# Loading the next pass's input into temporary tiles ahead of time, and storing the output from another DMA queue

**Trace summary.** One profiled execution on the slowest core, in us unless ns is written; L12 is line 12 of the kernel. 1 busy time (PEld: TensorE's weight loads), 2 busy tenths in 40 slices (PEclk: granted clock), 3 DMA queues, 4 the chain that ended last, 5 costly groups with the idle time before them and its releaser, 6 DMA issues.

```text
span 1777.1 us, 18380 instructions; the slowest of 8 cores (1760.5 to 1777.1 us)
## 1 busy us (share of the span) xinstructions
PE 1464.7 (82%) x6448; PEld 645.9 (36%) x6448; DVE 631.8 (36%) x1058; ACT 558.7 (31%) x920; POOL 86.9 (5%) x97
## 2 busy tenths in 40 slices
PE   4648899999658799999646488999996588999996
PEld 2213334444223344444332133344442133344443
DVE  2557342110554432110515573521105633521105
ACT  3551631212422631212225526311124226312122
POOL 1000000000000000000000000000000000000000
PEclk8769999999769899999767699899998789999998
DMA  9331828554722527538530137274273124161722
GB/s 196 45 35 16 105 28 103 57 66 56 95 24 31 65 30 90 63 34 106 119 119 1 25 47 99 32 107 57 34 100 61 24 42 70 24 103 24 98 33 95
DMA packets 125897, 113.61 MB, mean 64 GB/s; under 512 B 2160, under 2 KB 121200, under 8 KB 125808
## 3 DMA queue, kind: packets, MB, share of 16 engines
q0 software_dynamic: 120624, 95.03, 41.4%
q1 hardware_dynamic: 5184, 17.40, 3.0%
HBM read 199.07 MB, written 8.39 MB: 117 GB/s over the span
## 4 chain that ended last, share of the span: by engine, by line
PE 69%; DVE 13%; ACT 8%; issue 5%; DMA 4%; DVEq 0%; SPq 0%; ACTq 0%
PE psb L441 64%; PE psb L459 3%; DMA BIG<-x 3%; DVE BIG L472 2%; DVE tmp L642 2%; ACT sq L456 2%; DMA wring<-w_down 2%; DVE BIG L511 1%; DVE H L513 1%; DVE tmp L674 1%; PE psb L858 1%; PE psb L881 1%; DVE tmp L754 1%; ACT rstd L449 1%; ACT tmp L666 1%
## 5 line engine op out<-in xcount | busy, mean ns | idle before, releaser
L441 PE MATMUL psb<-BIG,wring 128*128 128x512 bf16 x3712 | 854.0, 391 | 27.7 <-DVE BIG L472 11.4
L441 PEld LDWEIGHTS psb<-BIG,wring 128*128 128x128 bf16 x3712 | 370.0, 100 | 502.8 <-issue 94.9
L441 PE MATMUL psb<-A,wring 128*128 128x512 bf16 x1920 | 442.0, 384 | 5.7 <-DMA wring<-w_down 5.7
L570 DVE TENSOR_TENSOR A<-A,psb 128x512 bf16<-128x512 bf16 x176 | 120.9, 687 | 439.5 <-PE psb L441 439.3
L441 PEld LDWEIGHTS psb<-A,wring 128*128 128x128 bf16 x1920 | 189.6, 99 | 237.3 <-issue 17.7
L559 ACT ACTIVATE A<-psb 128x512 bf16<-128x512 f32 x176 | 104.6, 597 | 431.8 <-PE psb L441 431.3
L511 DVE TENSOR_TENSOR BIG<-BIG,rstd 128x512 f32<-128x512 f32 x128 | 87.6, 684 | 342.8 <-ACT rstd L451 342.8
L456 ACT ACTIVATE sq<-psb 128x512 bf16<-128x512 f32 x128 | 76.3, 596 | 339.4 <-PE psb L441 339.4
L459 PE MATMUL psb<-sq,ONES 128*128 128x512 bf16 x256 | 100.7, 420 | 80.6 <-ACT sq L456 78.2
L472 DVE SCALAR_TENSOR_TENSOR BIG<-H,VEC,rstd 128x512 bf16<-128x512 f32 x128 | 86.2, 745 | 100.1 <-ACT rstd L451 100.1
L456 ACT ACTIVATE sq<-H 128x512 bf16<-128x512 f32 x128 | 76.7, 625 | 83.9 <-DVE H L513 77.5
(11 more groups left out here) (88 smaller groups left out, 617.0 us busy)
## 6 DMA issues: line engine op xcount, KB each, us to landing
wring<-w_down POOLq DMA_DIRECT2D x16, 1408.0 KB, 14.9
wring<-w_gate POOLq DMA_DIRECT2D x20, 1024.0 KB, 11.8
wring<-w_up POOLq DMA_DIRECT2D x20, 1024.0 KB, 11.8
wring<-e_w_in POOLq DMA_DIRECT2D x10, 1024.0 KB, 26.3
BIG<-x SPq DMA_DIRECT2D x16, 512.0 KB, 8.6
out<-BIG SPq DMA_DIRECT2D x16, 512.0 KB, 3.0
wring<-o_w_in POOLq DMA_DIRECT2D x6, 1024.0 KB, 12.0
wring<-e_w_out POOLq DMA_DIRECT2D x4, 1024.0 KB, 11.5
```

What stands on the lines that cost most here:

```text
L441: op("pe", lambda e, i=i: e.matmul(ps_ap, lhsT=lhs[i], rhs=rhs[i], start=(i == 0), stop=(i == n - 1)), reads=[lhs[i], rhs[i]], writes=[ps_ap])
L570: op("dve", lambda e, ps=ps, hc=hc: e.tensor_tensor(out=A[:, hc, tk], in0=A[:, hc, tk], in1=ps[:], op=ALU.mult), reads=[A[:, hc, tk], ps[: ...
```

**Starting point.**

| | before |
|---|---|
| median of 3 runs | 1775.4 us (1774.44 to 2008.64) |
| profiled execution, its own time | 1778.63 us |
| its span, slowest core | 1777.1 us (cores 1760.5 to 1777.1) |
| PE / DVE / ACT busy | 82% / 36% / 31% |
| share of the chain that ended last | PE 69%, DVE 13%, ACT 8%, issue 5%, DMA 4% |
| of it, waiting for loads of x (`DMA BIG<-x`) | 3% |
| loads of x | 16 of 512 KB, median 8.6 us from issue to landing |
| stores of the output | 16 of 512 KB, median 3.0 us |

**Computes.**

```python
D_MODEL = 1024; BATCH = 8; SEQ = 2048; DEPTH = 2; FFN_HIDDEN = 2816

def swiglu(h, w_gate, w_up, w_down):
    return (jax.nn.silu(h @ w_gate) * (h @ w_up)) @ w_down

def reference(x, ...):
    h = x
    for layer in range(DEPTH):
        hn = rms_norm(h, norm_mix_pre[layer])
        # layer 0: input projection, RG-LRU scan and short convolution, output projection
        # layer 1: input projection, pooling and spatial gating, output projection
        m = even_mixer(hn, ...) if layer % 2 == 0 else odd_mixer(hn, ...)
        h = h + rms_norm(m, norm_mix_post[layer])
        f = swiglu(rms_norm(h, norm_ffn_pre[layer]), w_gate[layer], w_up[layer], w_down[layer])
        h = h + rms_norm(f, norm_ffn_post[layer])
    return h
```

**Modification.** All loads of a pass are issued together, each block as two DMAs of 256 KB into the 16 temporary tiles `TMP`, which the mixers use. In the first pass that is at the start; for the second pass it stands in program order ahead of the down projection of the last FFN of the first pass, on SP, which has nothing else to issue by then. The stores move from SP to POOL. The interleaving between the passes is gone: the pending norm comes first, then the eight stores through the upper staging buffers, then the eight load transposes of the next pass.

```diff
+            if before_down is not None:
+                before_down()
             S.mark("  down")
...
-                op("sp", lambda e, xt=xt, blk=blk: e.dma_start(out=xt, in_=x[t0 + blk * P:t0 + (blk + 1) * P, :]),
-                   writes=[xt], dma=xsem[i])
                 for half in range(2):
+                    i = (2 * blk + half) % 16
+                    xt = TMP.items[i]
+                    xstage[(ps_, blk, half)] = xt
+                    op("sp", lambda e, xt=xt, blk=blk, half=half: e.dma_start(
+                        out=xt[:, 0:512], in_=x[t0 + blk * P:t0 + (blk + 1) * P, half * 512:(half + 1) * 512]),
+                       writes=[xt[:, 0:512]], dma=xsem16[i])
...
-                tok = op("sp", lambda e, ot=ot, blk=blk: e.dma_start(out=out[t0 + blk * P:t0 + (blk + 1) * P, :], in_=ot),
+                tok = op("pool", lambda e, ot=ot, blk=blk: e.dma_start(out=out[t0 + blk * P:t0 + (blk + 1) * P, :], in_=ot),
                          reads=[ot], dma=osem[i])
...
             if ps_ == 0:
-                run(load_gen(0, range(0, 2 * NB)))
+                issue_loads(0, range(0, 2 * NB))
+            run(load_gen(ps_, range(0, 2 * NB)))
             pre_norm(layers[0], 0)
...
-                pending = ffn(l, nxt, pending)
-                if nxt is not None:
-                    run(pending)
+                pre = None
+                if nxt is None and ps_ + 1 < NPASS:
+                    pre = lambda ps_=ps_: issue_loads(ps_ + 1, range(0, 2 * NB))
+                pending = ffn(l, nxt, pending, pre)
+                run(pending)
             mark(f"p{ps_} store")
-            lockstep([pending, store_gen(ps_, range(0, NB), STG_LO)])
-            if ps_ + 1 < NPASS:
-                lockstep([store_gen(ps_, range(NB, 2 * NB), STG_LO), load_gen(ps_ + 1, range(0, NB))])
-                run(load_gen(ps_ + 1, range(NB, 2 * NB)))
-            else:
-                run(store_gen(ps_, range(NB, 2 * NB), STG_LO))
+            run(store_gen(ps_, range(0, 2 * NB), STG_HI))
```

More of the change, by code:

```diff
@@ L549, in pipeline, with ffn @@
                 stageB(items[-1], ctx[-1])
-        def ffn(l, nxt, pending):
+        def ffn(l, nxt, pending, before_down=None):
             def gate_steps(Wg, g, nq, tile):
@@ L844, in build_program, with issue_loads, load_gen @@
         stg_cnt = {"x": 0, "o": 0}
-        def load_gen(ps_, blks):
+        xstage = {}
+        xsem16 = [S.dma_sem(f"xs{i}") for i in range(16)]
+        def issue_loads(ps_, blks):
             t0 = ps_ * T
             for blk in blks:
-                i = stg_cnt["x"] % NSTG
-                stg_cnt["x"] += 1
-                xt = STG_HI[i]
-                op("sp", lambda e, xt=xt, blk=blk: e.dma_start(out=xt, in_=x[t0 + blk * P:t0 + (blk + 1) * P, :]),
-                   writes=[xt], dma=xsem[i])
-                for half in range(2):
+                for half in range(2):
+                    i = (2 * blk + half) % 16
[4 more added lines that the diff above has]
+                       writes=[xt[:, 0:512]], dma=xsem16[i])
+        def load_gen(ps_, blks):
+            for blk in blks:
+                if (ps_, blk, 0) not in xstage:
+                    issue_loads(ps_, [blk])
+                for half in range(2):
+                    xt = xstage.pop((ps_, blk, half))
                     ps = PS.get()
                     for q in range(4):
-                        c = half * 4 + q
-                        op("pe", lambda e, ps=ps, q=q, c=c, xt=xt: e.transpose(out=ps[:, q * P:(q + 1) * P], in_=xt[:, c * P:(c + 1) * P], identity=IDENT[:]),
-                           reads=[xt[:, c * P:(c + 1) * P], IDENT[:]], writes=[ps[:, q * P:(q + 1) * P]])
+                        op("pe", lambda e, ps=ps, q=q, xt=xt: e.transpose(out=ps[:, q * P:(q + 1) * P], in_=xt[:, q * P:(q + 1) * P], identity=IDENT[:]),
+                           reads=[xt[:, q * P:(q + 1) * P], IDENT[:]], writes=[ps[:, q * P:(q + 1) * P]])
                     dst = H[:, half * 4:half * 4 + 4, blk * P:(blk + 1) * P]
```

**Forecast.** The prediction saw the gain in the 74.8 us chain between the passes, with 22.2 us of load waits. Its sum was 1775.4 - 22 (waits) - 6 (transposes) + 2 (end) = 1749 us, range 1738 to 1759.

**After the run.** The edit saved 1.2% of the run time.

The kernel became faster by 1.2%: against the kernel before its time is 0.9883 (95% interval 0.9862 to 0.9903), so 1775.4 us become about 1754.6 us. The profiled execution took 1758.02 us, its span 1756.5 us on the slowest core (1742.9 to 1756.5 on the eight). In some executions of either kernel the cores of a die show a lower granted clock and a longer time; all comparisons leave those out, which is why plain medians are not used.

What follows compares the result with a forecast made beforehand.

Steps and rivals of the forecast that it cites:

- Four waits for loads, 22.2 us, disappear: Between the passes: loads of x need only free temporary tiles, so they land during the FFN and 22.2 us of waits go.
- Another 6 us, because load transposes no longer alternate with stores: Between the passes: load transposes follow each other without a hand-over to a store, saving some 6 us, an estimate.
- The start changes little: At the start: several transfers were already in flight, so issuing all loads at once should change little; no term in sum.
- its way to a slower kernel: Start loads lose 12 us to weights, prefetch starves FFN weights, stores crawl at both ends: 1782 us; chance of slower 0.03.
- The end loses 2 us: At the end: stores start some 10 us later and squeeze through four buffers, so the last copy slips by about 2 us.
- Prefetch and weights do not collide: In the layers: second-pass weights behind POOL's stores are needed much later; prefetch starving FFN weights only in the slower case.

**Why the prediction was right on the time, and what its terms missed.**

The kernel was forecast at 1749 us, 1738 to 1759, and measured 0.9883 of 1775.4 us, about 1754.6 us. The main cause of the gain is that the second pass's loads no longer stand on the path between the passes: that stretch fell from 75.4 to 41.9 us, by 33.5 us, and with the loads alone made to wait for the norm between the passes again the kernel took 1.0022 of the time before and that stretch 61.3 us. The right mechanism stands behind the largest term, but that the time stayed inside the range is in part luck: the gain between the passes was put 5.5 us too low and the start 8.9 us too cheap, and the two errors partly cancelled.

1. **Four waits for loads, 22.2 us, disappear: right.** The loads of the second pass left SP from 534.5 us on, while layer 1's mixer ran, more than 300 us before they were used, and no wait for a load is left between the passes.

2. **Another 6 us, because load transposes no longer alternate with stores: the wrong reason, and too small.** With the old order put back and the loads left early, the stretch took 41.3 us, not more than 41.9; over the eight cores the medians are 41.2 and 39.4 us, so the order is worth some 2 us at most. What the sum missed was a loop in the kernel before. The prediction had each load wait until its buffer was free, but for the four on the chain the buffers had been free since 878.75 us, and they left at 880.66 to 912.62 us. Each load stood on SP behind a store, that store waited for copies of transposes, and these stood on PE behind the transposes of the load before: three rounds of 10.7 us, in which only 4.4 to 6.0 us show as a wait for the DMA. With the old order and late loads, but all of them issued at once into tiles of their own, the stretch fell to 56.4 us, so opening this loop is worth 19.0 us (queue, buffers and size of the loads changed together there). Issuing the loads early on top of that is worth 56.4 - 41.3 = 15.1 us. The prediction counted the waits that the chain names and not the transposes, copies and issues that the loop had put in series with them: 33.5 us went, 11.3 us beyond the waits, where 28 were forecast.

3. **The start changes little: wrong, and the largest miss.** The first projection starts at 54.28 us, not 45.37, so 8.9 us are lost. The prediction named the cause, shorter rows that lose share against the weights, and priced it at 12 us in its way to a slower kernel, but gave it no term in the sum. With the first pass loaded as 16 DMAs of 256 KB with rows of 4 KB, the first projection starts at 46.75 us; with 8 DMAs of 512 KB at 45.72 us, and the kernel took 0.9853 of the time before. The changed kernel moves the same 4.82 MB through SP's queue in those first 46 us in 2880 packets instead of 1728, while the DMA engines are busy throughout (a DMA share of 1.02). Between 10 and 30 us, where both queues have work, the input's queue and the weights' queue move equal numbers of packets: 1114 and 1179 before, 1512 and 1514 after, 1181 and 1180 with 16 DMAs of 4 KB rows. So halved input packets about halve what the input gets for each packet of weights (1.8 KB and not 3.4 KB), and 2.74 MB of it come through in these 20 us and not 3.97. The Trainium skill, "DMA: Bandwidth & Descriptors", section "Queues, rings and completion order", says that a DMA engine takes turns between the queues that have work and changes only at the end of a packet. The equal counts agree with taking turns. In that section of the Trainium skill a packet is typically several descriptors, while the profile's packets of x are single rows (1024 more of them with halved rows); whether the two mean the same unit no run here shows.

4. **The end loses 2 us: the right direction, 3.6 us measured.** From the last norm statistics to the end it takes 28.26 us instead of 24.68. The prediction let the last copy slip by 2 us, since all stores come behind the norm and share four buffers. The chain does wait 5.2 us there for a store that holds a buffer, but the copy slipped by 1.0 us only (1749.80 - 1728.24 = 21.56 us into the stretch, before 1773.01 - 1752.42 = 20.59); the rest came behind it, 6.7 us from the start of the last copy to the end and not 4.1, with the last store landing in 4.2 us and not 3.0. With the stores on SP and the new order the end took 27.2 us (26.1 to 26.2 on six of the eight cores), with the stores on POOL and the old order 26.5 us: each of the two parts costs 1 to 2.5 us.

5. **Prefetch and weights do not collide: right.** The layers of pass 1 took 818.23 us instead of 817.45, with the loads among them, and those of pass 2 813.83 us instead of 814.24, although two weight loads now stand behind the stores on POOL.

So the measured sum is -33.5 + 8.9 + 3.6 + 0.4 = -20.6 us where -22 - 6 + 2 = -26 us were forecast. Moving the stores to another queue is not needed once the loads go early: with the stores put back on SP alone the kernel took 0.9865 (0.9845 to 0.9885) against 0.9883 (0.9862 to 0.9903). The Trainium skill, "Trainium Kernel Development and Optimization", section "Key Constraints", says that DMAs issued from SP, ACT and POOL share the same 16 DMA engines and that issuing from several saves only issue time; these two ratios agree with it. In the kernel before, where the loads went late, the shared queue was part of the loop; a second queue alone, without the early loads and their own tiles, was not tried. The lowest ratio measured is that of the changed kernel with rows of 4 KB in the first pass, 0.9853 (0.9838 to 0.9869), whose interval overlaps that of the changed kernel.

**What to carry to other kernels.**

When a chain shows the same DMA wait several times, look at the issuing engine's own queue: if a load stands there behind a store that depends on the load before, the whole round is in series, and more can be gained than the waits that the chain names: here 33.5 us, where the waits were 22.2 us. The early loads of this kernel waited only for their place in the issuing engine's queue and for their buffers, and left at 534.5 us, although the call stands ahead of the last down projection; check when these two are free, not where the call stands. When a load is cut in pieces, keep the contiguous rows long where it competes with another queue: here rows of 4 KB instead of 2 KB gave back 7.5 us at the start, beside the weights; without that competition it was not measured.

**What the runs showed of the hardware that was not expected.**

Two DMA queues that both had work moved equal numbers of packets, whatever a packet held: beside the weights, the input moved 1114 packets against 1179 with rows of 4 KB and 1512 against 1514 with rows of 2 KB between 10 and 30 us, which is 3.97 against 2.74 MB. With DMAs of 256 KB in both cases, rows of 2 KB instead of 4 KB let the first projection start at 54.28 us and not at 46.75 us.

The landing time of the same 512 KB store went with the order of the work and not with the queue. Its median was 3.0 us from SP before and 3.0 us from POOL in the old order, where the first four stores of a round leave some 2 us apart. It was 4.4 us from POOL and 4.8 us from SP in the new order, where they leave 0.6 us apart. That the spacing is the cause was not isolated: in the kernel before, two stores between the passes that left 2 us apart took 6.0 and 5.1 us, and with the second pass's loads issued late, beside the stores, the median was 6.5 us.
